# The channel sums of a convolution norm: by Pool additions and one product each, for token tiles 2 to 7

**Profile.** How to read it: one execution, slowest core, us unless ns; L and a number is a source line. 1 busy time by engine, 2 the same in 40 slices (tenths; PEclk the granted TensorE clock), 3 DMA queues, 4 the chain that set the end, 5 groups by cost and what they waited for, 6 DMA issues and landing times.

```text
span 2397.9 us, 40703 instructions; the slowest of 8 cores (2392.3 to 2397.9 us)
## 1 busy us (share of the span) xinstructions
PE 2323.3 (97%) x14144; PEld 1168.1 (49%) x14144; DVE 1311.1 (55%) x1977; ACT 1173.2 (49%) x1680; POOL 386.1 (16%) x515
## 2 busy tenths in 40 slices
PE   7999999999999889999999999999999999999998
PEld 3555555556555444444444444444444444444443
DVE  3666665666666874555553544536354545355334
ACT  4787788788888883444442331313222232224120
POOL 4444344344343340000000000000000000000000
PEclk9999999999999999999999999999999999999999
DMA  9566373564560555433335443434344333424240
GB/s 161 90 112 98 64 126 51 100 106 66 101 113 22 143 97 129 106 88 89 90 76 157 123 139 105 159 115 145 128 132 139 125 124 116 139 88 161 79 156 36
DMA packets 95977, 263.59 MB, mean 110 GB/s; under 512 B 9920, under 2 KB 34624, under 8 KB 92224
## 3 DMA queue, kind: packets, MB, share of 16 engines
q1 hardware_dynamic: 77008, 195.69, 25.1%
q0 software_dynamic: 18768, 65.28, 19.0%
HBM read 275.88 MB, written 61.87 MB: 141 GB/s over the span
## 4 chain that ended last, share of the span: by engine, by line
PE 87%; ACT 4%; DVE 4%; issue 3%; POOL 1%; DMA 1%; DVEq 0%; ACTq 0%; POOLq 0%; SPq 0%
PE psb L413 86%; ACT L434 1%; PE psb L418 1%; ACT sb_F L434 1%; DVE sb_YT L482 1%; DVE sb_Tb L466 1%; DVE sb_F L616 1%; DMA sb_W<-w 1%; ACT sb_U L434 0%; ACT sb_rso L434 0%; POOL sb_F L455 0%; DVE sb_ub L466 0%; DMA sb_y<-yD 0%; DVE sb_vt L473 0%; DVE sb_Qp L442 0%
## 5 line engine op out<-in xcount | busy, mean ns | idle before, releaser
L413 PE MATMUL psb<-sb_xT,sb_W 128*128 128x512 bf16 x2560 | 738.2, 383 | 28.2 <-DMA sb_xT<-xt 11.3
L413 PE MATMUL psb<-sb_hT,sb_f1r 128*128 128x512 bf16 x2816 | 681.2, 379 | 0.0
L434 ACT ACT_TABLE_LOAD x271 | 347.7, 1283 | 287.5 <-DVE sb_mv L908 129.7
L413 PEld LDWEIGHTS psb<-sb_hT,sb_f1r 128*128 128x128 bf16 x2816 | 273.4, 98 | 325.9
L413 PE MATMUL psb<-sb_W,sb_xT 128*128 128x128 bf16 x2048 | 402.6, 220 | 5.5 <-DVE sb_vt L473 4.1
L413 PE MATMUL psb<-sb_wf,sb_actb 128*128 128x512 bf16 x1408 | 346.4, 379 | 0.4 <-DVE sb_actb L442 0.3
L413 PEld LDWEIGHTS psb<-sb_xT,sb_W 128*128 128x128 bf16 x2560 | 239.7, 98 | 195.6 <-issue 45.0
L413 PE MATMUL psb<-sb_xT,sb_wj 128*128 128x512 bf16 x1024 | 314.9, 379 | 2.8 <-ACT sb_hT L434 1.3
L442 DVE TENSOR_TENSOR sb_actb<-sb_sg,psb 128x512 bf16<-128x512 f32 x176 | 118.6, 685 | 270.4 <-PE psb L413 168.0
L434 ACT ACTIVATE sb_sg<-psb 128x512 f32<-128x512 f32 x176 | 102.7, 596 | 296.2 <-PE psb L413 294.0
L413 PEld LDWEIGHTS psb<-sb_W,sb_xT 128*128 128x128 bf16 x2048 | 194.5, 98 | 69.4 <-issue 13.5
(11 more groups left out here) (91 smaller groups left out, 2760.3 us busy)
## 6 DMA issues: line engine op xcount, KB each, us to landing
sb_f1r<-f1D SPq DMA_DIRECT2D x176, 512.0 KB, 3.9
sb_Tp<-tp POOLq DMA_DIRECT2D x32, 512.0 KB, 10.1
yD<-sb_YT SPq DMA_DIRECT2D x32, 512.0 KB, 11.2
sb_y<-yD SPq DMA_DIRECT2D x64, 256.0 KB, 3.7
sb_R<-x SPq DMA_DIRECT2D x32, 512.0 KB, 3.9
out<-sb_R SPq DMA_DIRECT2D x32, 512.0 KB, 2.6
sb_W<-w POOLq DMA_DIRECT2D x47, 256.0 KB, 5.9
f1D<-wf POOLq DMA_DIRECT2D x22, 512.0 KB, 7.3
```

The costliest lines, as they stand in the source:

```text
L413: return P.add("pe", lambda e: e.matmul(o, lhsT=l, rhs=r, start=start, stop=stop), ks(lhsT, rhs), out.k, dur=max(60, fsz(r)) / 2400.0 + 0. ...
L434: return P.add("act", lambda e: e.activation(out=o, in_=i, func=func, **kw), rd, out.k, dur=0.19 + fsz(o) / 1200.0 + 0.09 * ptr, tbl=ACT_S ...
```

**Old kernel.**

- median time (3 runs): 2399.17 us (2399.16 to 2399.67)
- the profiled execution's own time: 2399.41 us
- span of the profile, slowest core: 2397.9 us (cores 2392.3 to 2397.9)
- PE busy: 2323.3 us (97%)
- DVE busy: 1311.1 us (55%)
- ACT busy: 1173.2 us (49%)
- Pool busy: 386.1 us (16%)
- PE's share of the chain that ended last: 87%
- mean granted TensorE clock, slowest core: 0.995

**Reference program.**

```python
D_MODEL = 1024; BATCH = 8; SEQ = 4096; CONV_TAPS = 31; FFN_HIDDEN = 2816

def layer_norm(x, g, b):
    mu = jnp.mean(xf, axis=-1, keepdims=True)
    var = jnp.mean(jnp.square(xf - mu), axis=-1, keepdims=True)
    return (xf - mu) * lax.rsqrt(var + LN_EPS) * g + b
...
proj = h @ w_in[l]          # q, forget logits, i, o gate, glu value, glu gate, gate A, gate B
o = hgrn2_recurrence(q, k, v, g)            # mixer A
y_a = (rms_norm(o, hg_norm_g[l]) * silu(o_gate)) @ w_hg_out[l]
u = glu_v * sigmoid(glu_g)                  # mixer B
u = causal_depthwise_conv(u, conv_w[l], conv_b[l])
u = silu(layer_norm(u, conv_ln_g[l], conv_ln_b[l]))
y_b = u @ w_conv_out[l]
mixed = sigmoid(gate_a) * y_a + sigmoid(gate_b) * y_b
h = layer_norm(ALPHA * h + mixed @ w_out[l], ln1_g[l], ln1_b[l])
h = layer_norm(ALPHA * h + swiglu(h), ln2_g[l], ln2_b[l])
```

**Change tried.** For token tiles 2 to 7, ACT squares each block `y` (bias added) into f32; Pool adds the eight blocks and the eight squares up in f32, and writes the last sum in bf16; PE multiplies each of the two sums once with the matrix of 1/1024. The sums of `y` leave out the convolution's bias; its mean over the channels, `mcb`, is computed once at the start and added when ACT reads the mean. `sum1` and `sum2` are the tiles `cvar` and `cmsq`. Tiles 0 and 1 keep the products of before.

```diff
--- before.py
+++ after.py
@@ -327,6 +327,8 @@
         pp = c("pp", [NPP], F32)
         lbt = c("lbt", [4, NH], F32)
         scm = c("scm", [TS], F32)
+        mcb = c("mcb", [1], F32)
+        cbs = c("cbs", [8], F32)
         st6 = [c(f"st{i}", [12], F32) for i in range(2)]
         mvs = [c(f"mv{i}", [2], F32) for i in range(2)]
         lgs = [c(f"lg{i}", [1], F32) for i in range(2)]
@@ -372,11 +374,13 @@
         cmean = b2("cmean", [TS], F32)
         cvar = b2("cvar", [TS], F32)
         cmsq = b2("cmsq", [TS], F32)
+        sum1, sum2 = cvar, cmsq
         un = [b2(f"un{i}", [8, TS], BF16) for i in range(2)]
         on = b2("on", [8, TS], BF16)
         wj = [tile(f"wj{i}", 71 * K + i * 8 * K, [4, 8, 128], BF16) for i in range(2)]
         b2 = Bump(conv_end, top)
         wj += [b2(f"wj{i}", [4, 8, 128], BF16) for i in range(2, 8)]
+        sqf = [tile(f"sqf{i}", 87 * K + i * 2 * K, [TS], F32) for i in range(2)]
         mix = [b2(f"mix{i}", [TS], BF16) for i in range(4)]
         sab = [[b2(f"sab{i}_{q}", [TS], F32) for q in range(2)] for i in range(2)]
 
@@ -582,6 +586,13 @@
 
         def cbv(j):
             return pp[24 + j:25 + j]
+
+        ps = newps()
+        mm(pv(ps, 0, 8), one[128:256], pp[24:32], True, True)
+        cp(cbs.all(), pv(ps, 0, 8))
+        relps(ps)
+        for w in (4, 2, 1):
+            tt((cbs if w > 1 else mcb)[0:w], cbs[0:w], cbs[w:2 * w], ALU.add)
 
         def cgv(j):
             return pp[32 + j:33 + j]
@@ -779,6 +790,8 @@
             yield
             p1, p2 = newps(), newps()
             for j in range(8):
+                if t > 1:
+                    break
                 cb_, _ = ring(cbf, "cbf")
                 cs_, _ = ring(csq, "csq")
                 ts(cb_.all(), ys[j].all(), cbv(j), None, ALU.add, ALU.bypass)
@@ -786,8 +799,24 @@
                 mm(pv(p1), ones1024.all(), cb_.all(), j == 0, j == 7)
                 mm(pv(p2), ones1024.all(), cs_.all(), j == 0, j == 7)
                 yield
-            cp(cmean.all(), pv(p1), eng="act")
-            act(cmsq.all(), pv(p1), AF.Square)
+            if t > 1:
+
+                for j in range(8):
+                    q, _ = ring(sqf, "sqf")
+                    act(q.all(), ys[j].all(), AF.Square, bias=cbv(j))
+                    if j == 0:
+                        first = q
+                        continue
+                    last = j == 7
+                    tt((cbf[0] if last else sum1).all(), (ys[0] if j == 1 else sum1).all(), ys[j].all(), ALU.add, eng="pool")
+                    tt((csq[0] if last else sum2).all(), (first if j == 1 else sum2).all(), q.all(), ALU.add, eng="pool")
+                    yield
+                mm(pv(p1), ones1024.all(), cbf[0].all(), True, True)
+                mm(pv(p2), ones1024.all(), csq[0].all(), True, True)
+                yield
+            mb = None if t <= 1 else mcb.all()
+            act(cmean.all(), pv(p1), AF.Identity, bias=mb)
+            act(cmsq.all(), pv(p1), AF.Square, bias=mb)
             relps(p1)
             tt(cvar.all(), pv(p2), cmsq.all(), ALU.subtract)
             relps(p2)
```

**Estimate beforehand.** The prediction took the merge stage to be bound by PE's matmuls. From 2399.2 us it took 18.1 for removed products and added 1.3 for the start and waits: about 2382 us, between 2377 and 2391.

**Effect.** The edit saved 0.55% of the run time.

The changed kernel takes 2387.8 us in the median against 2399.4; the ratio is 0.9945, 95% interval 0.9931 to 0.9958, so about 13 us faster. (In some executions of every kernel here the cores of one half of the chip run at a lower clock, as in one of the changed kernel's six, 2703.5 us; it is in its median, and such executions are in no ratio and no other comparison.) The profiled execution took 2388.81 us, its slowest core 2387.1.

The account below looks back on a forecast made before the run.

Parts of the forecast that it names:

- PE bounds the merge stage: Merge stage, eight token tiles in succession with the next tile's convolution norm beside them: PE busy 60.00 of each 60 us.
- 84 slots of 0.216 us are 18.1 us: Tiles 2 to 7 on PE: 16 products with the ones matrix become 2 per tile, saving 18.1 us, all on the path.
- The casts taken off DVE count for nothing: Merge stage, DVE: 48 casts go, but they are off the path, so no time was counted for them.
- Pool's additions, 19 us a tile, end in time: Merge stage: 14 Pool additions take 19 of a tile's 56 us; tile 7's sums end near 1229, PE needs them from 1237.
- The way to a slower kernel: Pool's additions slow beside DVE or held by a weight load; PE waits about 6 us in six tiles, about 2418 us; slower 0.06.
- 1 us for waits where tile 2 has less slack: Merge stage: an allowance of 1 us for waits at tile 2, the first tile with Pool's sums.
- The start costs 0.3 us: Kernel start: the small product and four additions for the mean of the convolution's bias cost about 0.3 us.

**Why the prediction was right, and which terms were mis-sized.**

The forecast was 2382 us, 2377 to 2391, faster with 0.88; measured were 2387.8 us, and by the ratio a gain of 13.2 us where 17.2 were forecast. The main cause of the gain is the one that was named: 84 products of 512 columns no longer take a slot on PE, which from 940 to 1300 us, most of the merge stage, waited for nothing. With eight products per sum put back and all else as changed, the kernel took 2401.7 to 2402.7 us, 14.5 us more than the changed kernel on the same chip, and its merge stage was 493.2 us in the mean of the cores against 492.6 before and 477.2 to 477.6 after the change.

**PE bounds the merge stage.** Right. It is busy 59.7 to 60.0 of 60 us after the change as well, in the two stretches looked at.

**84 slots of 0.216 us are 18.1 us.** Right in kind, slightly large. A core whose clock stayed whole in the merge stage went from 492.2 us to 474.8 or 475.5, so 16.7 to 17.4 us; the mean of the cores gained 15.4. What is missing to 18.1 is in the trace: more cores had a fall of the clock in that stage (six of eight against two, 0.9 us in the mean at 1.7 each), and PE has new waits, which come below.

**The casts taken off DVE count for nothing.** Right as far as seen: in the kernel with the products put back they stayed away, and it was no faster than the kernel before (2402.2 us against 2401.0 in the mean).

**Pool's additions, 19 us a tile, end in time.** Right. Fourteen of them take 19.8 us (118.7 us for 84). Tile 7's sums were ready at 1207.0 us, earlier than the 1229 forecast, and PE's product started at 1224.6. Tile 2, which was thought to be tight, had its sums at 929.4 and its first product at 946.3. The way to a slower kernel, Pool late and PE waiting some 6 us a tile, did not occur: PE waited for no sum of Pool's.

**1 us for waits where tile 2 has less slack.** A wait near tile 2 was rightly expected, but the term was too small, and the larger part is elsewhere. Near 930 us three of eight cores had PE waiting 1.4 to 2.8 us, behind ACT's squares of tile 2, which stood ahead of the read that PE needed and waited for a late block of `y` and for Pool: 0.75 us in the mean, 2.8 on the slowest core. The forecast looked only at whether the sums are ready in time, not at what the squares hold up in ACT's queue. And from 940 to 1300 us PE started 1657 to 1662 weight loads in place of 1668 or 1669, so 1.7 us in the mean, with waits for DVE on all eight cores. With 12 of Pool's 14 additions left out these waits were gone on all eight and the 1668 were back, so it is Pool's additions that make DVE late (with the 84 products put back the waits were gone too: PE then comes later to what it needs); the path runs by way of DVE's additions with two inputs in SBUF, whose mean went from 0.69 to 0.84 us. (The whole time of that kernel, 0.9943 of before, shows nothing of it, since it had 14 falls of the clock in the merge stage, counted over its cores, against 6 and 8.) Together 2.4 us in the mean in place of 1.

**The start costs 0.3 us.** The other term that was too small. Its own product does take tenths of a microsecond (0.57 us, while PE is waiting for its first input), but with the small product and its four additions put alone into the kernel before, that kernel took 1.0012 of its time (1.0002 to 1.0022), 2.9 us more. The forecast's sum (2399.2 - 18.1 + 0.3 + 1.0) with 2.9 in place of 0.3 and 2.4 in place of 1.0 gives 2386.4. That is an estimate, and that it comes so near the 2387.8 measured is partly luck, for the 2.9 can be anything from 0.5 to 5.3.

What the start does: the granted clock of TensorE falls to its lower level for a short time after some of PE's waits in the first stage, and does so on more cores when the product stands at the head of PE's queue. Near 404 us it fell on 34 of 48 cores in six profiles with that product and on 2 of 16 in two without, and ten steps of the recurrence around it take 145.6 to 146.6 us against 144.8. Moving the product to late in the first stage brought 144.8 back, and that kernel took 2385.6 us, 0.9936 of before (0.9923 to 0.9949); but this interval overlaps that of the change, its first stage ended at 870.4 us where the changed kernel's ended at 870.2 and 871.2, and the mean of its cores over all executions compared was 2379.8 us against 2380.2 and 2380.9. So what the start costs inside the changed kernel is not shown, and it looks like less than the 2.9 us that it cost alone. The order of the last first-stage steps explains little: with that order as before, they took 110.0 us in the mean, against 110.8 and 109.7 in the changed kernel. What stays open is how the product at the start moves the cores: PE's first real products begin at 8.5 us with it and 8.9 to 9.0 without, and nothing in the profile ties that to the clock 400 us later but the counts above.

**From the mean of the cores to the slowest.** The forecast took its terms off the time as if every core gained alike. In the two profiles the mean span fell by 14.0 us and the slowest core's by 10.8, for the spread of the cores was 5.6 and 10.9 us. Two profiles overstate this: over all executions compared the spread was 7.4 to 7.9 us in the mean before and 9.1 after, and on one chip the mean span fell by 14.5 us and the time by 13.3. About 1 us was lost here.

**What to carry to other kernels.**

Where one engine has no idle time, a price per slot read from the starts of neighbouring instructions, times the slots removed, is a good forecast; then look for idle engines that can take the work far enough ahead of its use, and measure that distance (17 us here). Being in time is not all: ask too what the new work slows down (DVE here) and what it stands ahead of in its engine's queue (ACT's squares here), and count the bounding engine's instructions in a fixed stretch, which showed a loss of 0.5% that the total time hid. A set-up instruction at the head of the bounding engine's queue is not priced by its duration: give it a run of its own. With eight cores the slowest sets the time, so compare cores without a fall of the clock for the mechanism, and the slowest for the time.

**What the runs showed of the hardware.**

**TensorE's clock.** The same wait can cost a fall of the clock on one core and none on another. On core 1 of the changed kernel the clock fell at 405.4 us, right behind waits of 1.1 and 0.9 us less than 2 us apart (0.79 of full speed over 402 to 410 us, which mixes the levels of 1.2 and 2.4 GHz), and waits of 1.1 and 1.0 us at the same place on core 7 of the kernel before left it at 1.00. The Trainium skill, "TensorE: Matmul & The Clock Gate", section "What's actually happening", says that the clock's control runs free of the kernel's start, so that the same work can meet it differently from one run to the next; the trace agrees (the changed kernel had such a fall near 404 us on 6 cores in one profile and on 4 in the other), and the two counts above (34 of 48, 2 of 16) show in addition that a kernel can shift the odds. One such fall in the merge stage took 1.3 to 1.7 us of a core's time in the kernel before (493.5 and 493.9 us against 492.2).

**DVE beside Pool.** DVE's additions with both inputs in SBUF became longer while Pool added, those with an input in PSUM did not. By form, busy us and mean ns, core 0 of before and core 7 of after, from 885 to 1345 us:

```profile
L466 DVE SCALAR_TENSOR_TENSOR sb_sab<-sb_sab,psb 128x512 f32<-128x512 f32 x123 | 82.9, 686 | 169.8 <-PE psb L413 126.8 <-ACT sb_sab L434 38.0 <-ACT sb_cmean L434 2.1
L442 DVE TENSOR_TENSOR sb_mix<-sb_sab,sb_sab 128x512 bf16<-128x512 f32 x60 | 41.2, 691 | 6.7 <-DVE sb_sab L466 3.3
```

```profile
L470 DVE SCALAR_TENSOR_TENSOR sb_sab<-sb_sab,psb 128x512 f32<-128x512 f32 x127 | 85.2, 683 | 185.2 <-PE psb L417 138.1 <-ACT sb_sab L438 46.0 <-ACT sb_sqf L438 0.8
L446 DVE TENSOR_TENSOR sb_mix<-sb_sab,sb_sab 128x512 bf16<-128x512 f32 x63 | 53.0, 854 | 6.7 <-DVE sb_sab L470 4.3
```

The first stays at 0.68 to 0.69 us, the second goes from 0.69 to 0.85 in the mean, and its longest from 0.69 to 1.79:

```profile
L446 DVE TENSOR_TENSOR sb_mix<-sb_sab,sb_sab x64: 673/692/1792, 901.6 to 1349.4; 128x512 bf16<-128x512 f32 x64
```

This is why DVE's busy time stayed at 1309 us (1311 before) though its casts were gone. With 12 of Pool's 14 additions a tile left out, the second came back to 0.71 us in the mean of the cores (0.84 in the changed kernel, from 940 to 1300 us), so Pool is the cause. DVE has idle time here, but its order is fixed, and so it still cost PE the waits of 0.5 to 1.5 us a core told above. The Trainium skill, "SBUF — State Buffer", section "Who interferes with whom", says that an addition with both inputs in SBUF contends with GpSimd's reads there; the trace agrees.
